# Depthwise convolution of a backbone block: products on ScalarE, additions on VectorE and GpSimd

**Profile.** The page is one execution under the profiler, slowest core; times in us unless marked ns, Lnnn a source line. Parts: engine busy times, 40 slices in busy tenths (PEclk is TensorE's granted clock), DMA queues, the critical chain, the costliest instruction groups (busy, mean ns, idle before and its releaser), DMA issues.

```text
span 2077.3 us, 21394 instructions
## 1 busy us (share of the span) xinstructions
PE 1665.6 (80%) x8643; PEld 891.2 (43%) x8643; DVE 806.8 (39%) x1252; ACT 378.3 (18%) x703; POOL 223.5 (11%) x354
## 2 busy tenths in 40 slices
PE   6987878897986888999969776999288777877781
PEld 2553437864445773544644332458122222222220
DVE  1436662325673335597561453435311111101114
ACT  2003322312312231012552210001000000000001
POOL 0000001100001111595000000100100000000001
PEclk9998885999995698999989898999599999999896
DMA  9122264003232002223102105652289999999993
GB/s 314 51 77 75 82 229 157 2 26 101 66 102 88 1 2 61 61 66 117 41 21 98 56 0 198 185 205 101 112 338 428 428 429 428 428 428 428 428 429 138
DMA packets 149192, 364.94 MB, mean 176 GB/s; under 512 B 5931, under 2 KB 118941, under 8 KB 135677
## 3 DMA queue, kind: packets, MB, share of 16 engines
q1 hardware_dynamic: 135824, 320.28, 40.8%
q0 software_dynamic: 5904, 26.19, 3.4%
q10 hardware_dynamic: 7390, 17.43, 2.2%
HBM read 329.76 MB, written 34.11 MB: 175 GB/s over the span
## 4 chain that ended last, share of the span: by engine, by line
PE 64%; DMA 14%; DVE 9%; issue 6%; ACT 5%; SPq 1%; POOL 0%; POOLq 0%; ACTq 0%; DVEq 0%
PE bank L450 22%; DMA arena<-in_e_w 10%; PE bank L2241 8%; PE bank L1942 5%; PE bank L449 3%; PE bank L1955 3%; PE bank L2255 2%; PE bank L777 2%; PE bank L914 1%; DMA mod_rows<-arena 1%; PE bank L904 1%; DMA arena<-in_w_ada 1%; PE bank L1478 1%; PE bank L1460 1%; PE bank L900 1%
## 5 line engine op out<-in xcount | busy, mean ns | idle before, releaser
L450 PE MATMUL bank<-arena 128*128 128x512 f32 x1136 | 521.7, 602 | 19.5 <-issue 14.5
L450 PEld LDWEIGHTS bank<-arena 128*128 128x128 f32 x1136 | 218.9, 193 | 242.6 <-issue 235.8
L2241 PE MATMUL bank<-arena 128*64 128x512 f32 x1088 | 264.5, 645 | 68.5 <-DMA arena<-in_e_w 51.0
L2241 PEld LDWEIGHTS bank<-arena 128*64 128x64 f32 x1088 | 82.1, 148 | 240.1 <-issue 175.8
L2255 PE MATMUL bank<-arena 128*64 128x512 f32 x544 | 130.4, 635 | 19.5 <-issue 10.1
L2298 DVE TENSOR_TENSOR arena<-arena,bank 128x512 f32<-128x512 f32 x17 | 17.4, 1026 | 312.6 <-PE bank L2241 312.6
L1942 PE MATMUL bank<-arena 128*128 128x512 f32 x256 | 112.1, 600 | 15.9 <-DMA arena<-in_ret_proj 15.9
L1226 DVE TENSOR_TENSOR arena<-bank,arena 128x256 f32<-128x256 f32 (+1 forms) x128 | 53.9, 482 | 145.4 <-PE bank L777 145.0
L1712 DVE SCALAR_TENSOR_TENSOR arena<-arena 128x512 f32<-128x512 f32 x90 | 102.8, 1142 | 3.2
L2255 PEld LDWEIGHTS bank<-arena 128*64 128x64 f32 x544 | 41.9, 146 | 97.2 <-issue 84.9
L1942 PEld LDWEIGHTS bank<-arena 128*128 128x128 f32 x256 | 49.1, 193 | 79.6 <-issue 79.4
(11 more groups left out here) (405 smaller groups left out, 2073.6 us busy)
## 6 DMA issues: line engine op xcount, KB each, us to landing
arena<-in_e_w SPq DMA_DIRECT2D x102, 2048.0 KB, 19.6
arena<-in_w_ada SPq DMA_DIRECT2D x24, 1024.0 KB, 6.6
arena<-in_w_in SPq DMA_DIRECT2D x21, 1024.0 KB, 5.7
arena<-in_w_in SPq DMA_DIRECT2D x33, 512.0 KB, 5.5
expert_rows<-arena SPq DMA_DIRECT2D x1, 12288.0 KB, 41.7
expert_rows<-arena ACTq DMA_DIRECT2D x17, 512.0 KB, 11.1
gate_tiles<-arena ACTq DMA_DIRECT2D x32, 256.0 KB, 2.1
arena<-gate_tiles SPq DMA_DIRECT2D x8, 1024.0 KB, 7.7
```

What stands on the lines that cost most here:

```text
L450: last = pe.matmul(lat[:, 0:LAT], lhs, k.hT[:, kt, CTX:TOK], start=(kt == 0), stop=(kt == KT - 1))
L2241: ins = pe.matmul(bank[2 + w][half(u), :], self.xT[:, kt, half(u)], k.we[name][u][:, kt, :], start=(kt == 0), stop=(kt == KT - 1))
```

**Timings so far.**

| what | value |
|---|---|
| median of three runs | 2078.27 us (2069.61, 2078.27, 2091.27) |
| profiled execution: its own time | 2079.12 us |
| profiled execution: its span | 2077.3 us |
| mean granted TensorE clock | 0.887 |
| busy: TensorE / VectorE / ScalarE / GpSimd | 1665.6 / 806.8 / 378.3 / 223.5 us |

**Reference program.**

```
u = cr['conv_val'] * sigmoid(cr['conv_gate'])
u = _depthwise_conv(u, lp['conv_w'], lp['conv_b'], 15, 15)     # 31 taps, 512 channels
u = silu(_layernorm(u, lp['conv_ln_g'], lp['conv_ln_b'], LN_EPS))
conv = u @ lp['conv_proj']
...
xc = _depthwise_conv(cr['lru_x'], lp['lru_conv_w'][d], lp['lru_conv_b'][d], *pad)
gate_r, gate_i = sigmoid(xc_blocks @ lru_wr + lru_br), sigmoid(xc_blocks @ lru_wi + lru_bi)
...                                                            # scan h, forward and backward
lru = (h * gelu(cr['lru_gate'])) @ lp['lru_proj']
```

**Patch.**

- ScalarE starts all four blocks (tap 0 with the bias). It then makes `U * w` for 75 of VectorE's 90 taps into a ring of four buffers, and for GpSimd's 30 taps into a ring of two. These six buffers lie in `V`, which holds the retention values later.
- VectorE goes through its three blocks in rotation: 75 plain additions, and 15 fused multiply-adds (every sixth tap). GpSimd only adds.
- ScalarE's eight evictions of lru_x and lru_gate tiles (`keep_lru`) come one after every 13 products.
- The retention values are evicted only after the convolution is done.

```diff
@@ -1327,6 +1327,25 @@
 XW = CTX + LP + LAT
 XL = CTX + LP
 EARLY = 3
+RING_V, RING_P = 4, 2
+
+
+def tap_order():
+
+    own, made = [], []
+    for t in range(1, CONV_K):
+        for j in range(EARLY):
+            n = len(own)
+            own.append((j, t, None if n % 6 == 5 else sum(x[2] is not None for x in own)))
+    for n, (j, t, slot) in enumerate(own):
+        if slot is not None:
+            made.append((False, n))
+        if n % EARLY == EARLY - 1:
+            made.append((True, n // EARLY))
+    return own, made
+
+
+TAPS, MADE = tap_order()
 
 
 class Stage3:
@@ -1348,7 +1367,8 @@
         self.rt = a.take(LAT)
         self.q, self.kk, self.V = a.take(2, LAT), a.take(2, TOK), a.take(NCH, BW)
         self.att = a.take(2, LAT)
-        self.part = a.take(1, LAT)
+        self.prod_v = self.V.rearrange("p a b -> p (a b)")[:, 0:RING_V * LAT].rearrange("p (a b) -> p a b", a=RING_V)
+        self.prod_p = self.V.rearrange("p a b -> p (a b)")[:, RING_V * LAT:(RING_V + RING_P) * LAT].rearrange("p (a b) -> p a b", a=RING_P)
 
         self.tab = Arena(k.sb, lru_at, lru_end).take(RCONST.shape[1])
         b = Arena(k.sb, conv_at, lru_at)
@@ -1379,21 +1399,14 @@
                 src = k.ins[name][0].rearrange("d (j q) a b -> q a (d j) b", q=2)[half]
                 dst = self.WB[HS * half:HS * half + HS, 8 * w:8 * w + 8, HS * half:HS * half + HS]
                 pool.dma_start(dst, src).then_inc(k.sem("wb_in"), 16)
-        plink = Chain(pool, k.sem("pool_step"))
-        pool.wait_ge(k.sem("cleared"), CLEARED["u"] + 1)
-        for j in range(EARLY, BT):
-            pool.wait_ge(k.sem("gated"), j + 1)
-            for t in range(CONV_K):
-                x, w, acc = self.U[:, j, t:t + LAT], k.col("conv_w", t * BT + j), self.acc[:, j, :]
-                if t == 0:
-                    plink(pool.tensor_scalar(acc, x, w, k.col("conv_b", j), ALU.mult, ALU.add))
-                    continue
-                plink(pool.tensor_scalar(self.part[:, 0, :], x, w, None, ALU.mult))
-                ins = pool.tensor_tensor(acc, acc, self.part[:, 0, :], ALU.add)
-                if t < CONV_K - 1:
-                    plink(ins)
-                else:
-                    ins.then_inc(k.sem("conv_share"), 1)
+        for t in range(1, CONV_K):
+            pool.wait_ge(k.sem("taps_for_pool"), t + 1)
+            if t > 1:
+                pool.wait_ge(k.sem("pool_step"), t - 1)
+            acc = self.acc[:, EARLY, :]
+            pool.tensor_tensor(acc, acc, self.prod_p[:, t % RING_P, :], ALU.add).then_inc(k.sem("pool_step"), 1)
+        pool.wait_ge(k.sem("pool_step"), CONV_K - 1)
+        pool.memset(k.small[:, 120:121], 0.0).then_inc(k.sem("conv_share"), 1)
 
         pool.wait_ge(k.sem("conv_done"), EARLY)
         pool.wait_ge(k.sem("conv_share"), BT - EARLY)
@@ -1532,15 +1545,27 @@
                 T, lat, _ = tile_banks(k, "cgate%d" % h, j)
                 act.wait_ge(k.sem("tile_done"), T + 1)
                 act.activation(k.Ac[:, 2 * h + j, :], lat, ACT.Sigmoid).then_inc(k.sem("tile_free"), 1)
-        for n in range(4):
-            T, lat, cb = tile_banks(k, "lx%d" % (n // 2), n % 2)
-            act.wait_ge(k.sem("tile_done"), T + 1)
-            act.activation(self.LX[:, n, LP:LP + CTX], cb[:, 0:CTX], ACT.Copy)
-            act.activation(self.LX[:, n, 2 * LP + CTX:2 * LP + CTX + LAT], lat, ACT.Copy).then_inc(k.sem("tile_free"), 1)
-        for n in range(4):
-            T, lat, _ = tile_banks(k, "lg%d" % (n // 2), n % 2)
-            act.wait_ge(k.sem("tile_done"), T + 1)
-            act.activation(k.Al[:, n, :], lat, ACT.Gelu_apprx_tanh).then_inc(k.sem("tile_free"), 1)
+        for j in range(BT):
+            act.wait_ge(k.sem("gated"), j + 1)
+            ins = act.activation(self.acc[:, j, :], self.U[:, j, 0:LAT], ACT.Identity, scale=k.col("conv_w", j),
+                                 bias=k.col("conv_b", j))
+            ins.then_inc(k.sem("taps_for_pool" if j == EARLY else "firsts"), 1)
+        per = len(MADE) // 8
+        for n, (for_pool, x) in enumerate(MADE):
+            if for_pool:
+                t = x + 1
+                if t > RING_P:
+                    act.wait_ge(k.sem("pool_step"), t - RING_P)
+                act.activation(self.prod_p[:, t % RING_P, :], self.U[:, EARLY, t:t + LAT], ACT.Copy,
+                               scale=k.col("conv_w", t * BT + EARLY)).then_inc(k.sem("taps_for_pool"), 1)
+            else:
+                j, t, slot = TAPS[x]
+                if slot >= RING_V:
+                    act.wait_ge(k.sem("tap_added"), 1 + max(y for y, tap in enumerate(TAPS) if tap[2] == slot - RING_V))
+                act.activation(self.prod_v[:, slot % RING_V, :], self.U[:, j, t:t + LAT], ACT.Copy,
+                               scale=k.col("conv_w", t * BT + j)).then_inc(k.sem("taps_for_vector"), 1)
+            if n % per == per - 1 and n // per < 8:
+                self.keep_lru(act, n // per)
         for n in range(4 * FILL, 4 * FILL + 8):
             gate_out(k, act, "merge%d" % (n // 2), n % 2)
         for n, (name, j) in enumerate(self.TAIL):
@@ -1549,6 +1574,9 @@
                 self.gate_scalar(act, n // 2)
             act.wait_ge(k.sem("tile_done"), T + 1)
             if name[:2] == "rv":
+                if name == "rv0" and j == 0:
+                    act.wait_ge(k.sem("conv_done"), EARLY)
+                    act.wait_ge(k.sem("conv_share"), BT - EARLY)
                 ins = act.activation(self.V[:, j, int(name[2]) * GW:int(name[2]) * GW + GW], lat[:, 0:GW], ACT.Copy)
             elif name[:2] == "rg":
                 ins = act.activation(k.At[:, 2 * int(name[2]) + j, :], lat, ACT.Silu)
@@ -1581,6 +1609,18 @@
             act.activation(self.Osq[:, h % 2, :], self.O[:, h % 2, :], ACT.Square).then_inc(k.sem("squared"), 1)
             act.wait_ge(k.sem("variance"), NORM["ret"] + h + 1)
             act.activation(self.ors[:, h % 2, :], self.ors[:, h % 2, :], ACT.Sqrt).then_inc(k.sem("root"), 1)
+
+    def keep_lru(self, act, x):
+
+        k = self.k
+        n = x % 4
+        T, lat, cb = tile_banks(k, ("lx%d" if x < 4 else "lg%d") % (n // 2), n % 2)
+        act.wait_ge(k.sem("tile_done"), T + 1)
+        if x < 4:
+            act.activation(self.LX[:, n, LP:LP + CTX], cb[:, 0:CTX], ACT.Copy)
+            act.activation(self.LX[:, n, 2 * LP + CTX:2 * LP + CTX + LAT], lat, ACT.Copy).then_inc(k.sem("tile_free"), 1)
+        else:
+            act.activation(k.Al[:, n, :], lat, ACT.Gelu_apprx_tanh).then_inc(k.sem("tile_free"), 1)
 
     def gate_scalar(self, act, u):
         k = self.k
@@ -1631,9 +1671,19 @@
             dve.wait_ge(k.sem("tile_free"), TILE0["cgate%d" % (j // 2)] + j % 2 + 1)
             u = self.U[:, j, CONV_K // 2:CONV_K // 2 + LAT]
             dve.tensor_tensor(u, u, k.Ac[:, j, :], ALU.mult).then_inc(k.sem("gated"), 1)
-        for j in range(EARLY):
-            dve.wait_ge(k.sem("gated"), j + 1)
-            self.conv_taps(dve, link, j)
+        dve.wait_ge(k.sem("firsts"), EARLY)
+        for n, (j, t, slot) in enumerate(TAPS):
+            acc = self.acc[:, j, :]
+            if n >= EARLY:
+                dve.wait_ge(k.sem("tap_added"), n - EARLY + 1)
+            if slot is None:
+                ins = dve.scalar_tensor_tensor(acc, self.U[:, j, t:t + LAT], k.col("conv_w", t * BT + j), acc, ALU.mult, ALU.add)
+            else:
+                dve.wait_ge(k.sem("taps_for_vector"), slot + 1)
+                ins = dve.tensor_tensor(acc, acc, self.prod_v[:, slot % RING_V, :], ALU.add)
+            ins.then_inc(k.sem("tap_added"), 1)
+        dve.wait_ge(k.sem("tap_added"), len(TAPS))
+        dve.memset(k.small[:, 121:122], 0.0).then_inc(k.sem("conv_done"), EARLY)
         dve.wait_ge(k.sem("cleared"), CLEARED["lx"] + 1)
         for u in range(8):
             if u % 2 == 0:
@@ -1700,20 +1750,6 @@
         link(dve.tensor_tensor(O, O, rs, ALU.mult))
         link(dve.tensor_scalar(O, O, k.col("ret_gn_g", h), k.col("ret_gn_b", h), ALU.mult, ALU.add))
         dve.tensor_tensor(k.At[:, h, :], k.At[:, h, :], O, ALU.mult).then_inc(k.sem("ret_out"), 1)
-
-    def conv_taps(self, eng, link, j):
-
-        k = self.k
-        for t in range(CONV_K):
-            x, w = self.U[:, j, t:t + LAT], k.col("conv_w", t * BT + j)
-            if t == 0:
-                link(eng.tensor_scalar(self.acc[:, j, :], x, w, k.col("conv_b", j), ALU.mult, ALU.add))
-                continue
-            ins = eng.scalar_tensor_tensor(self.acc[:, j, :], x, w, self.acc[:, j, :], ALU.mult, ALU.add)
-            if t < CONV_K - 1:
-                link(ins)
-            else:
-                ins.then_inc(k.sem("conv_done"), 1)
 
     def lru_conv(self, dve, link, u):
@@ -2479,6 +2515,10 @@
     "gates_out1",
     "gates_in0",
     "gates_in1",
+    "firsts",
+    "taps_for_pool",
+    "taps_for_vector",
+    "tap_added",
 ]
 
 NAMES = ["x", "c", "ctx", "c_ctx", "w_ada", "b_ada", "norm1_g", "norm2_g", "w_in", "b_merge", "rwkv_mu_prev",
```

**After the run.** Run time went up by 0.61%.

| kernel | median us | range | runs |
|---|---|---|---|
| before | 2077.87 | 2069.61 to 2091.27 | 20 |
| changed | 2093.63 | 2078.61 to 2103.69 | 20 |

Ratio changed to before: 1.0061, 95% interval 1.0044 to 1.0078: slower by 0.6%, about 13 us (the medians of the two rows lie 15.8 us apart, their means 13.7 us). Run again on another occasion it was 1.006 (1.0032 to 1.0088). One profiled run of each kernel lies within the spread of its times (span 2077.3 us before, 2083.8 us changed), so the spans are not subtracted; the stage is.

A forecast was written before the change was run, and what follows sets the result against it. TensorE was taken as the bound up to the LRU gate matmuls, with the taps' saving off the path. 2078 us plus about 10 us of TensorE waits made 2088; it predicted 2087 us, within 2074 to 2107.

The forecast's parts named there:

- the sum: The prediction's total: 2078 us plus about 10 us of TensorE waits before the LRU gate matmuls, 2088 us.
- The saving lies off the path: VectorE's convolution taps and two LRU convolutions end with 6 us of slack, so faster taps save no time.
- An eviction every 10 us against tiles of 6.9 us: Before the LRU gates: one ScalarE eviction per 13 products, each 10 us, while lru_gate tiles come every 6.9 us.
- the second merge tile hit: Last lru_gate tile freed near 938.5 us; the second merge tile, needing its banks, started at 928.7 us before.
- Nothing gives it back later: From 977 us on everything moves by about 10 us, since the chain there begins at TensorE.
- GpSimd's cost to VectorE: In the taps: 0.6 us of VectorE's time per GpSimd operation, 18 to 22 us for thirty additions.
- The clock: TensorE's gaps pull down its granted clock in the merge tiles, counted only in the loss to about 2106 us.
- the likeliest case: TensorE loses about 10 us in three waits before the LRU gate matmuls; 2087 us predicted.
- its strongest loss: VectorE gains little and pays 99 us for new waits, last eviction near 953 us, clock falls: about 2106 us.
- ScalarE alone would cause no wait: If ScalarE alone set the pace, 8.7 us per eviction, TensorE would not wait: 2078 us.

**Why the prediction held, and where a term was off.**

The forecast was no change beyond 1%, a little slower: 2087 us from 2078, by TensorE's waits for late evictions. Measured were 2093.63 us against 2077.87, ratio 1.0061 (1.0044 to 1.0078), inside the range of 2074 to 2107 us. The mechanism was right; the term that was too small is when the last lru_gate eviction is done. The forecast had it 84.9 us into the stage (from the last gating multiplication to the LRU gate matmuls), it was 87.6 us, and the loss became 13 us where the sum had 10.

**The main cause.** TensorE waits for PSUM banks. ScalarE evicts the lru_x and lru_gate tiles only after every 13 products, and its products wait for VectorE to free ring buffers (12.6 us of waits in all), because VectorE's additions are slowed by GpSimd's (1069 ns in the mean beside them, 0.69 us without them). The last of these evictions started 87.0 us into the stage, against 68.1 us before, and 75.1 us would have been in time. TensorE waited 8.8 us in four waits, and everything after moved: the stage went from 123.0 to 136.0 us. Both links were cut alone. With the evictions dealt by TensorE's pace (every 8 products from the lru_gate tiles on, and two merge evictions among them) the stage took 123.1 us and the ratio to before was 0.999. With GpSimd's additions moved to VectorE, and the evictions still after every 13 products, TensorE's waits fell to 1.6 us, the stage to 125.2 us and the ratio to 0.9987.

**The saving lies off the path: right.** The prediction read 6 us of slack between the taps and the gate matmuls. In the kernel with the evictions dealt by TensorE's pace the last VectorE addition starts 20 us sooner than the last tap of before, and the time is that of before. With 15 of 31 taps left out of the kernel before, the stage stayed at 123.1 us.

**An eviction every 10 us against tiles of 6.9 us, and the second merge tile hit: right in kind, the step too short.** Over all eight evictions (857.4 to 933.7 us) a step was 10.9 us, over the last four 10.2 us. Part of this cancelled by luck: counted back from the last one in steps of 10 us, the first eviction would have been done near 15 us into the stage, and it was done at 11.6 us. The second merge tile started 12.5 us later than before, where the sum had 10 us. The prediction had three waits; there were four, 8.8 us together.

**Nothing gives it back later: right.** From the LRU gate matmuls to the end the kernel took 1100.7 us before and 1101.1 us changed.

**GpSimd's cost to VectorE: too small.** The prediction priced 30 GpSimd additions at 0.6 us of VectorE's time each, 18 to 22 us in all. The additions took 1069 ns in the mean against 681 in the median, the fused ones 876 against 740: 75 x 0.388 + 15 x 0.136 = 31 us, 1.04 us each. The 0.6 us had been a mean over 61 operations of two kinds, and only the dearer kind was left. The trace of the kernel before tells them apart: the 29 taps of VectorE that started during an addition of GpSimd took 1.64 us instead of 0.75 us, the 59 that started during a multiplication 0.75 or 1.06 us. At that price, 0.89 us, thirty additions come to 27 us (an estimate). The taps took 88 us instead of 83. This is the source of the step that was too short: VectorE paces ScalarE's products, and the products the evictions.

**The clock: left out of the likeliest case, and not what the sum lacked.** The prediction put the fall of the granted clock only into its strongest loss (2106 us). It came in the ordinary case: 0.66 and 0.64 after waits of 2.75 and 3.56 us, and the two tiles there took 8.49 and 8.80 us where the one between them took 7.13 us at 1.00, 3.0 us together. But ScalarE waited for none of these tiles, so the last lru_gate eviction, and with it the second merge tile, would have come no sooner with a full clock; TensorE would have waited 3.0 us longer instead. This is read from the trace: no run kept the clock up and left the evictions late.

**ScalarE alone would cause no wait: nearly right.** The prediction had 8.7 us per eviction at ScalarE's own pace and a time of 2078 us. The kernel before, with 105 products that nobody reads put between its evictions, gave 8.4 us per eviction (a product every 0.61 us, where the prediction had 0.59), waits of 1.6 us, a stage of 125.2 us and a ratio of 1.0007 (0.9982 to 1.0031). What the prediction left out is that ScalarE cannot run ahead from the start: it waited for the fourth lru_x tile until 40.7 us into the stage, and the last lru_gate eviction started at 76.2 us, 1.1 us after TensorE wanted the bank.

**What to carry to other kernels.**

Work put into the queue of an engine that evicts for another delays the evictions by its own length and by what it waits for, and here the waits were the dearer part: the products alone made the stage 2 us longer, with their waits 13 us. Deal evictions by the pace of the engine that needs the banks, and ask what the inserted work itself waits for. Speeding up work that ends before its reader is ready buys nothing, however much it is. Before giving VectorE help from GpSimd, compare what the helper's operation costs VectorE with what it saves: here 1.04 us against 0.69 us.

**What the runs showed of the hardware.**

- A VectorE addition of 128x512 float32 took 0.68 us alone and up to 1.77 us beside a GpSimd addition. In the kernel before, a fused multiply-add of VectorE that started during a GpSimd addition took 1.64 us, and one that started during a GpSimd multiplication 1.06 us at most, against 0.75 us alone. Moving GpSimd's 30 additions to VectorE cut VectorE's busy time in additions from 75.7 to 65.1 us.
- ScalarE's SBUF product of 128x512 is 0.71 us long but 13 in a row took 7.96 us: durations overlap by 0.1 us, and the pace (0.61 us) is read from the starts.
- TensorE's granted clock fell after waits of 2.75 and 3.56 us; after waits of 0.36 and 2.17 us in the same stretch it did not. The two tiles there took 8.49 and 8.80 us, where the tile between them took 7.13 us at a granted clock of 1.00. The second profiled run of the changed kernel had the same three: 8.49, 7.13 and 8.80 us.
